# Summing expert rows with two 64-token matmuls on the diagonal quarters of the array

### What does this kernel compute?

```python
def block(args):
    xb, eb, gb = args
    h = jnp.einsum('ped,pd->pe', expert_u[eb], xb)
    return jnp.einsum('pe,ped->pd', jax.nn.gelu(h, approximate=False) * gb, expert_v[eb])
```

### What does the change do?

In `Mixing.pe`, for each half of the 1024 output columns, the matmul of 128 rows and 128 columns of the array becomes two, one for partitions 0 to 63 and one for 64 to 127. Each takes the diagonal 64x64 block of `diag` and the same 64 partitions of the ring and of `acc`. The off-diagonal blocks of `diag`, which hold zeros, are no longer loaded. The loop in `mix_rest` and `seed` stay as they are.

```diff
             for a in range(2):
-                mm = pe.matmul(self.acc[:, a * 512:(a + 1) * 512], self.diag[:, m % DRING, :],
-                               self.ring[:, k, D + a * 512:D + (a + 1) * 512],
-                               start=inside and opens, stop=False, skip_group_check=True)
+                for r in (slice(0, 64), slice(64, P)):
+                    mm = pe.matmul(self.acc[r, a * 512:(a + 1) * 512], self.diag[r, m % DRING, r],
+                                   self.ring[r, k, D + a * 512:D + (a + 1) * 512],
+                                   start=inside and opens, stop=False, skip_group_check=True)
             mm.then_inc(self.combined, 1)
```

### Where does the old version spend its time?

How to read it: one execution, slowest core, us unless ns; L and a number is a source line. 1 busy time by engine, 2 the same in 40 slices (tenths; PEclk the granted TensorE clock), 3 DMA queues, 4 the chain that set the end, 5 groups by cost and what they waited for, 6 DMA issues and landing times. The chain is left out here.

```text
span 2098.0 us, 19959 instructions
## 1 busy us (share of the span) xinstructions
PE 1632.6 (78%) x6227; PEld 1004.7 (48%) x6227; DVE 1274.9 (61%) x2916; ACT 611.5 (29%) x1673; POOL 650.2 (31%) x526
## 2 busy tenths in 40 slices
PE   7978866898588985969468779868887667878777
PEld 6667734676255543857235557523333223333332
DVE  4246644126699547899577567986666445555553
ACT  2122232112255433233447423323223211111111
POOL 0000000002143334344234344434444254554550
PEclk9959986699699997989768899989989979998998
DMA  4200010145799988677578799889999799999996
GB/s 159 87 1 1 1 31 0 70 141 230 283 392 389 397 299 320 241 281 273 205 282 333 281 384 408 328 336 422 421 422 420 313 415 421 420 421 421 420 420 280
DMA packets 88211, 596.30 MB, mean 284 GB/s; under 512 B 11268, under 2 KB 14468, under 8 KB 16952
## 3 DMA queue, kind: packets, MB, share of 16 engines
q0 software_dynamic: 73728, 536.90, 63.5%
q1 hardware_dynamic: 13240, 57.46, 7.5%
q10 hardware_dynamic: 1152, 0.81, 0.1%
HBM read 593.04 MB, written 2.10 MB: 284 GB/s over the span
## 5 line engine op out<-in xcount | busy, mean ns | idle before, releaser
L202 POOL DMA_INDIRECT ring<-in_expert_uv,idx x352 | 451.3, 1282 | 1203.1 <-DVE gates L1443 500.4
L293 PE MATMUL acc<-ring,diag 128*128 128x512 f32 x1120 | 555.1, 645 | 117.2 <-ACT diag L276 111.0
L245 DVE CUSTOM_DVE_ANT_0 ring<-ring,y 128x1024 f32<-128x1024 f32 x352 | 419.9, 1222 | 123.8 <-DMA ring<-in_expert_uv,idx 122.0
L293 PEld LDWEIGHTS acc<-ring,diag 128*128 128x128 f32 x1120 | 222.4, 206 | 402.8 <-issue 400.8
L1699 PE MATMUL acc<-big_ring,big_diag 128*128 128x512 f32 x640 | 316.6, 653 | 99.7 <-ACT big_diag L1686 99.7
L1663 DVE CUSTOM_DVE_ANT_0 big_ring<-big_ring,y 128x1024 f32<-128x1024 f32 x160 | 195.9, 1226 | 187.4 <-DMA big_ring<-in_expert_uv,stage 187.4
L1699 PEld LDWEIGHTS acc<-big_ring,big_diag 128*128 128x128 f32 x640 | 130.2, 209 | 286.2 <-issue 154.5
L1644 POOL DMA_INDIRECT big_ring<-in_expert_uv,stage x160 | 195.4, 1221 | 180.9 <-PE acc L1699 149.7
L267 ACT ACTIVATE acts<-dots 128x2 f32<-128x2 f32 x176 | 35.6, 202 | 394.9 <-DVE dots L245 320.7
L1497 PE MATMUL key_banks<-xnT,w_blocks 128*128 128x256 f32 x512 | 117.3, 383 | 1.6 <-DVE xnT L1542 1.6
L1682 ACT ACTIVATE big_acts<-big_dots 128x4 f32<-128x4 f32 x40 | 8.2, 206 | 338.9 <-DVE big_dots L1663 338.9
(11 more groups left out here) (310 smaller groups left out, 1937.5 us busy)
## 6 DMA issues: line engine op xcount, KB each, us to landing
w_blocks<-in_w_in SPq DMA_DIRECT2D x18, 1024.0 KB, 7.9
w_blocks<-in_w_pq SPq DMA_DIRECT2D x16, 1024.0 KB, 7.1
w_blocks<-in_w_out SPq DMA_DIRECT2D x8, 1024.0 KB, 8.7
ring<-in_expert_uv,idx POOLq DMA_INDIRECT x352, 9.7
big_ring<-in_expert_uv,stage POOLq DMA_INDIRECT x160, 27.4
h<-in_x SPq DMA_DIRECT2D x4, 512.0 KB, 6.1
keysT<-in_keysT SPq DMA_DIRECT2D x2, 1024.0 KB, 4.8
out<-h SPq DMA_DIRECT2D x4, 512.0 KB, 3.1
```

Of the source, the lines that this page charges most:

```text
L202: pool.indirect_dma_start(self.ring[:, k, :], None, self.uv, row).then_inc(self.full[k], 16)
L245: dve.tensor_tensor_reduce(out=self.ring[:, k, 0:D], in0=self.ring[:, k, 0:D], in1=self.xn[:, tt, :], scale=1.0, scalar=0.0, op0=ALU.mult, ...
L293: mm = pe.matmul(self.acc[:, a * 512:(a + 1) * 512], self.diag[:, m % DRING, :], self.ring[:, k, D + a * 512:D + (a + 1) * 512], start=ins ...
```

### How long did it take before?

| | |
|---|---|
| time, median of 3 | 2102.62 us (2096.77 to 2107.38) |
| the profiled execution | 2099.84 us, span 2098.0 us |
| PE busy | 1632.6 us (78%), 6227 matmuls |
| DVE busy | 1274.9 us (61%) |
| ACT busy | 611.5 us (29%) |
| POOL busy | 650.2 us (31%) |
| DMA | 596.30 MB, mean 284 GB/s |

### What did the forecast say?

PE and DVE were taken to set the pace from 500 to 1200 us, and DMA after that. 2102.6 us plus 9 us landing from the 13 us of shape changes gave about 2112 us, range 2088 to 2180.

### Did it help?

The kernel needs nearly the same time, 0.46% more.

| | before | with the quarters |
|---|---|---|
| time, median | 2101.9 us (2096.77 to 2107.38, 6 runs) | 2113.05 us (2109.9 to 2116.58, 6 runs) |
| ratio to before, 95% interval | | 1.0046 (1.003 to 1.0062) |
| span of the profiled execution | 2098.0 us | 2114.8 us |

The kernel became slower by 0.46%, some 10 us. The ranges of single runs do not meet.

What follows compares the result with a forecast made beforehand.

Steps and rivals of the forecast that it cites:

- Two split matmuls take the time of one whole: Row sums at L293: a pair of quarters overlaps and takes about one whole matmul's time, near 460 ns.
- Nothing is gained: Row sums at L293: no time saved, as 512 columns stream either way.
- The second weight load adds something: Row sums at L293: a second weight load is added; no separate size given.
- The change of shape adds 0.05 us at each of some 260 changes, 13 us: Steps between layer and rows before 1200 us: each change of the array's shape adds 0.05 us, 13 us together.
- Most of it lands, 9 us: Before 1200 us: most of the 13 us reaches the kernel's time, as PE is 70 to 90% busy; 9 us added.
- After 1200 us DMA absorbs it: From 1200 us on: DMA is the bound, share 0.91 to 1.01, PE busy 110.83 of 140 us at most; added cost hidden.
- The way to the other side, quarters one after the other at about 2450 us: Row sums at L293: quarters run serially, 235 us more PE before 1200 us, about 2450 us; no chance of its own.

Runs made afterwards that it cites:

- column halves: Against the kernel with the quarters: array split by its columns alone, two matmuls of all 128 rows and 64 columns each; 2112.37 us, ratio 1.0043 to before.

### Why was the prediction right, and where its steps were off?

The main cause of the measured outcome: the kernel is 0.46% slower (2113.05 us against 2101.9) because TensorE's array changes between the whole and the split shape wherever layer matmuls and expert rows alternate, and each way there and back costs PE 0.345 us. The trace shows the weights for the other shape loaded only when its matmuls start, and not 0.2 us ahead under the last matmuls, as within one shape. The changes that pay add up to some 15 us of PE time, and about two thirds of it, 9.7 us, reaches the end of the kernel. With the quarters kept only in the 112 steps that run without the layer, the kernel took 2103.79 us, the same as before (ratio 1.0003); with the shape changed twice in every row, with half as many split matmuls, it took 2123.87 us (1.0103).

- Two split matmuls take the time of one whole: held. The prediction went by matmuls of the layer that use other parts of the array and take 69 and 43 ns each instead of 125. The quarters start 7 ns apart (36 ns in rows that began after a wait) and the pairs follow every 429 ns, as the whole matmuls do; the line is busy 550.0 us instead of 555.1. (The 460 ns of the prediction hold the modelled end of the last matmul.)
- Nothing is gained: held, but for 53 ns at each of some 48 rows that PE starts after an idle wait within the ring's rows, 2.5 us in all. The same 512 columns stream either way, and where PE does not wait weight loads were hidden already. Doubling the whole-array weight loads (four matmuls of 256 columns for each row) moved the time by a ratio of 1.0006 (0.9993 to 1.0019).
- The second weight load adds something: missed. Two quarters' loads overlap each other, and PEld's busy time at the line fell from 222.4 to 171.2 us.
- The change of shape adds 0.05 us at each of some 260 changes, 13 us: both factors were off by three to four times, in opposite directions. There are 142 changes, 115 of them before 1200 us. 108 have a whole-array neighbour, and 83 of these show the price in the records: 0.144 us into the quarters (38 times) and 0.201 us or a little more back (45 times), 14.7 us together. The price was put so low because the timeline, which merges records, shows no gap between three groups of the layer's matmuls that use different parts of the array. The single records do, for two other groups: the last whole-array matmul (L932 in the kernel before) and the first of the group on half the array's columns behind it (L937) start 205 ns apart, where 112 ns is the step, and the next comes 160 ns on instead of 109. That is the same 144 ns, and it was there to be read. By the Trainium skill, page "TensorEngine Tiling (Array Packing)", section "Tiling Modes", changing the mode drains TensorE, while changing only the tile does not; the trace agrees, with 0.144 and 0.201 us for the former and 7 to 36 ns between two tiles of one mode.
- Most of it lands, 9 us: held, as two thirds did. The ratio of 1.0046 is 9.7 us out of 14.7. With the shape changed in every row it was 21.7 us, where the 154 rows summed before the last stretch would pay 154 x 0.345 = 53 us and PE's busy time there grew by 45 us, a share of 0.4 to 0.5. It lands where PE is the engine waited for. The projection has 20 ways in and 19 back beside whole-array neighbours, 7.0 us, and its length was 254.9 and 254.7 us in the two kernels with every row on a split array against 249.7, 251.0 and 250.8 us in the three without one there, about 4.3 us more. The projection out of the layer (out_project) has 4 ways in and 3 back, 1.2 us, and took 52.7 us in both of the two against 51.7, 51.6 and 51.6 us, so that nearly all of it landed. The last steps of the layer (the scores, 18 changes) took 121.6 us against 122.3.
- After 1200 us DMA absorbs it: held, most clearly with the shape changed in each row, where the last stretch of the ring took 320.2 us against 320.5 though PE was busy 28 us longer. DVE's choosing runs there as well; which of the two sets the pace there was not taken apart. The reading behind this step was too low: PE is not busy at most 110.83 of 140 us after 1200 us, but 100.78 of 122 us (83%) in the scores, which absorbed their changes all the same. The end of out_project, up to 1230 us, did not.
- The way to the other side, quarters one after the other at about 2450 us, did not come: writing one bank from two halves of the rows, on different partitions of it, cost nothing. (Its 235 us would have been nearer 262, the line's busy time from 450 to 1200 us.)

The predicted 2112 us lies 1 us from the median, closer than its steps deserve: a price per change that was more than three times too small stood with a number of changes that was about three times that of those that paid, and that the two cancelled was luck. Two stages cannot be priced from single traces. The delta rule took 230.2 us in the profiled execution of before and 233.6 us with the quarters, but 236.3 and 236.1 us in the two other kernels that leave the array whole there; attention took 185.3 and 187.5 us, but 185.7 and 188.5 us in those two. So of the 9.7 us some 5.4 are found, in the projection and in out_project; how the rest divides between the delta rule and attention stays open.

### What carries over to other kernels?

Splitting the array costs nothing while neighbours have the same split, and 0.345 us of TensorE for each way there and back between whole-array and split matmuls that follow each other without a wait; where the engine stood idle before the change, nothing was added. It saved next to no time here, as the whole matmul and the pair of quarters stream the same 512 columns. So before such a change count the places where shapes meet, with what the neighbours use, and price them from a place in the trace where shapes already meet, at the starts of single records, for the merged timeline hides gaps under the modelled ends of matmuls. Keep matmuls of one shape together, and put a split where another engine sets the pace.

### What did the runs show of the hardware?

- Two matmuls on different parts of the array started 7 ns apart, or 36 ns in rows that began after a wait, and the pairs followed every 429 ns, as whole-array matmuls of 512 float32 columns do. That holds for diagonal quarters and for column halves that read the same 128 partitions.
- The weights of the other shape are not loaded ahead: the load starts with its matmul after a change, and 0.22 us before it within one shape. Where the array already stood at another shape (layer matmuls on 16 of its rows), going to quarters cost what going to the whole array had: at three of the four places where PE did not wait the start came 304 ns after the last layer record in both kernels.
- Leaving the split shape costs more than entering it. The first matmul of the new shape comes 93 ns late on entering and 97 ns on leaving, the second 51 and 104 ns. That the difference of 53 ns is near that of the loads (133 ns for a quarter, 190 for the whole array) suggests that the second load is what shows there. Rows that start after an idle wait, with no change of shape, fit: the second record or pair follows after 451 ns with 64 columns of weights (quarters and column halves) and after 504 ns with 128, where 429 is the step. No run took it apart. By the Trainium skill, page "TensorE: Matmul & The Clock Gate", section "LDWEIGHTS (loading the stationary operand)", a load's time goes by its columns and not by its rows; the traces agree within 4 ns: 133 ns for 64x64, 137 ns for 128 rows x 64 columns, and 190 ns for 128x128.
